# Evictions ahead of the next weight split, and weights split three pieces ahead

## The chip, the cores and the metric

One core of one Trainium2 chip runs the whole program. The metric is device time in microseconds, from three runs of the kernel. One more execution was taken by the hardware profiler; all durations below come from it.

## What is computed

A block of two layer stacks over 256 tokens of width 2048, all in float32. The first stack is an HGRN and an RG-LRU mixer, then an mLSTM mixer, each with a gated embedding (PLE) behind it; the second has two layers of an SSD mixer beside latent attention, cross-attention and a SwiGLU. What matters here is that nearly all time is projections, activations (256 x 2048) times a weight matrix:

```python
u = hn @ e_w_in[j]                      # HGRN, LRU
...
x = x + mixed.astype(x.dtype)
x = x + memory_cross_attention(h, m, w_xq[l], w_xk[l], w_xv[l], ...)
x = x + swiglu(h, w_gate[l], w_up[l], w_down[l]).astype(x.dtype)
```

## The kernel before

**Pieces.** Every weight matrix is streamed in 585 pieces, numbered through the program, mostly 128 x 2048 (1 MB). Some are smaller: the PLE pieces are 128 x 1024. SyncE's queue (`sp_stream`) loads piece p into raw buffer `p % RAW` (`w_raw`, four of them) once the low split of piece p - RAW is done.

**Splits.** To keep float32 accuracy on TensorE each piece is split in two. `split_hi` (L438, ScalarE) rounds it to `w_hi`, `split_lo` (L446, VectorE) writes the rest, raw minus `w_hi`, to `w_lo`. There are two sets of `w_hi` and `w_lo`; the split of piece p + 2 waits until TensorE is done with piece p. TensorE (`pe_gemm`) multiplies both halves into PSUM banks `G`: L535 and L536 feature-major ("fm", 32 matmuls a piece), L527 to L529 token-major ("tm", 24 a piece).

**Chunks and evictions.** One to four pieces make a chunk, which accumulates in one of two bank sets. Behind a chunk's last piece it is evicted: for "fm" ScalarE copies one half (`other_half`, L591), VectorE adds the other (L669), scales by the row norm (L677) and, in convolutions, applies the taps (L739, L741). For "tm" ScalarE scales into the arena (L637, L640), or for a gate takes the sigmoid (L646), whereupon VectorE multiplies (L725) and adds to the residual (L727), and ScalarE squares it (L558). Chunks of kind "rescol" are added to the residual by `evac_early` (L659, L662), which already stands in front of the low split.

**Order.** Each engine runs its own program in order; semaphores tie them together. `act_gemm` and `dve_gemm` walk the pieces of a stage: at piece p first the split of p + 2, then `then(p)`, which runs the steps that an agenda holds for this piece (parts of the mixers, such as table preparation, LRU scan, attention, norms), and behind the last piece of a chunk the eviction. The agenda of steps is filled by `begin` from a feed, and by evictions themselves (`finish`). Stages in time: hgrn, lru, e_out_a, e_out_b, ple0, gate0, mlstm, mlstm_gate, o_out, ple1, gate1, then for each of two layers ssd, qk, z, va, out_a, out_b, xq, xkv, xo and three times up and down. At the handovers "hgrn", "lru_scan", "ml_heads" and "xatt0", "xatt1" TensorE, ScalarE and VectorE drain and wait for each other (L779).

Of the kernel before, what the change touches and what calls it, by code (L numbers as in the profile page):

```python
# [31 lines left out]
NT = T // P  # L32
KT = D // P
EPS = 1e-6
RAW = 4
NEG = -1e30
LRU_C = 8.0
TWO_PI = 6.283185307179586
# [96 lines left out]
def build(nc, dram, out_ap):  # L135
    ctx = ExitStack()
    with ctx:
        def sb(name, shape, dt=F32):
            return ctx.enter_context(nc.sbuf_tensor(name, shape, dt))
# [3 lines left out]
        def S(name):  # L143
            if name not in sems:
                sems[name] = ctx.enter_context(nc.semaphore(name))
            return sems[name]
# [3 lines left out]
        xs_, ys_ = sb("x_halves", [P, KT, 2, T], F32R), sb("y_halves", [P, KT, 2, T], F32R)  # L150
        xh, xl, yh, yl = xs_[:, :, 0, :], xs_[:, :, 1, :], ys_[:, :, 0, :], ys_[:, :, 1, :]
        raw = [sb(f"w_raw{i}", [P, 2048]) for i in range(RAW)]
        whi = [sb(f"w_hi{i}", [P, 2048], F32R) for i in range(2)]
        wlo = [sb(f"w_lo{i}", [P, 2048], F32R) for i in range(2)]
        other_half = sb("other_half", [P, 2, T])
        ident = sb("ident", [P, P])
        identb = sb("identb", [P, P], BF16)
# [239 lines left out]
        def wait(eng, s, v):  # L397

            if v > 0:
                eng.wait_ge(s, v)  # L400
# [7 lines left out]
        def sp_stream(sp):  # L408

            def x_part(j):  # L410
                sp.dma_start(x_raw[:, 4 * j:4 * j + 4, :], dram["xT"][:, 4 * j:4 * j + 4, :]).then_inc(S(f"xT_loaded{j}"), 16)

            def x_tokens():
                for t in range(NT):
                    sp.dma_start(res[:, t, :], dram["x"][0, t * P:t * P + P, :]).then_inc(S(f"x_loaded{t}"), 16)

            for name in cuts_of:
                for c in plans[name]:
                    for j in range(c.q):
                        p = c.p + j  # L420
                        if p < RAW:
                            x_part(p)
                        if p == RAW:
                            x_tokens()

                        wait(sp, S("lo_ready"), p - RAW + 1)
                        k, w = piece_shape[p]
                        sp.dma_start(raw[p % RAW][:, 0:k * w], dram[f"s_{name}"][p - first_piece[name], :, 0:k * w]
                                     ).then_inc(S(f"piece_landed{p % RAW}"), 16)

        def split_hi(act, p):

            if p >= PIECES:
                return
            wait(act, S(f"piece_landed{p % RAW}"), 16 * (p // RAW + 1))
            wait(act, S("piece_done"), p - 1)
            n_ = piece_shape[p][0] * piece_shape[p][1]
            act.activation(whi[p % 2][:, 0:n_], raw[p % RAW][:, 0:n_], ACT.Copy).then_inc(S("hi_ready"), 1)  # L438

        def split_lo(dve, p):  # L440

            if p >= PIECES:
                return
            wait(dve, S("hi_ready"), p + 1)
            n_ = piece_shape[p][0] * piece_shape[p][1]
            dve.tensor_tensor(wlo[p % 2][:, 0:n_], raw[p % RAW][:, 0:n_], whi[p % 2][:, 0:n_].bitcast(F32),  # L446
                              ALU.subtract).then_inc(S("lo_ready"), 1)

        agenda = {}
# [38 lines left out]
        def pe_gemm(pe, name, feed=None, laid=None, xt=False):  # L488

            begin(pe, name, feed)  # L490
            for at, c in enumerate(plans[name]):
# [3 lines left out]
                for j in range(c.q):  # L495
                    p = c.p + j
                    wait(pe, S("lo_ready"), p + 1)
                    kn, w = piece_shape[p]
                    hi, lo = (v[p % 2][:, 0:kn * w].rearrange("p (k n) -> p k n", n=w) for v in (whi, wlo))
                    for k in range(kn):  # L500
                        kk = c.kp * j + k
                        first, last = kk == 0, kk == c.kt - 1
# [58 lines left out]
        def act_gemm(act, name, feed=None):  # L561
            begin(act, name, feed)
            then(act, first_piece[name] - 0.5)
            for c in plans[name]:
                for j in range(c.q):
                    split_hi(act, c.p + j + 2)
                    then(act, c.p + j)
                evac_act(act, name, c)

        def evac_act(act, name, c):  # L570
            free = S(f"set_free{c.c % 2}")
# [177 lines left out]
        def dve_gemm(dve, name, feed=None):  # L749
            begin(dve, name, feed)  # L750
            if name[:-1] not in ("qk", "z", "va", "out_a", "out_b"):
                all_out(dve, name)
            then(dve, first_piece[name] - 0.5)
            for c in plans[name]:
                for j in range(c.q):
                    if j == c.q - 1:
                        evac_early(dve, c)
                    split_lo(dve, c.p + j + 2)
                    then(dve, c.p + j)
                evac_dve(dve, name, c)  # L760

        tallies = {}

        def n(eng, name, k=1):

            key = (eng.engine, name)
            tallies[key] = tallies.get(key, 0) + k
            return tallies[key]
# [1441 lines left out]
        def _(act):  # L2210
# [12 lines left out]

            act.wait_ge(S("first_const"), 32)
            quad(0)
            for p in range(2):
                split_hi(act, p)
                quad(p + 1)
            act.wait_ge(S("eps_set"), 1)
# [2 lines left out]
                act.wait_ge(S("const"), CONSTS)  # L2232
                prep_act(act)

            act_gemm(act, "hgrn", {0: [lambda: quad(3)], 2: [squares], 3: [lambda: n(act, "fm_full")], 6: [prep]})
            handover(act, "hgrn")
            act_gemm(act, "lru", between(hgrn_act(act), HGRN_STEPS))
            handover(act, "lru_scan")
# [66 lines left out]
        def _(dve):  # L2305
# [13 lines left out]

            dve.wait_ge(S("first_const"), 32)  # L2320
            quad(0)
            for p in range(2):
                split_lo(dve, p)
                quad(p + 1)

# [1 line left out]
                dve.wait_ge(S("const"), CONSTS)  # L2327
                prep_dve(dve)

            dve_gemm(dve, "hgrn", {0: [lambda: quad(3)], 2: [stats], 3: [lambda: row_dve(dve)], 6: [prep]})  # L2330
            handover(dve, "hgrn")
            dve_gemm(dve, "lru", between(hgrn_dve(dve), HGRN_STEPS))
            handover(dve, "lru_scan")
# [160 lines left out]
```

## Time and profile before

| | |
|---|---|
| median of 3 runs | 3806.07 us (3805.93 to 3813.15) |
| profiled execution | 3805.58 us, its span 3803.8 us |
| TensorE matmuls busy | 3562.6 us, 94% |
| VectorE busy | 2114.1 us, 56% |
| ScalarE busy | 1704.2 us, 45% |
| mean granted TensorE clock | 0.974 |
| loaded from HBM | 623.88 MB, 165 GB/s over the span |

Busy times are sums over instructions of an engine. The granted clock is a share of full speed: 1.00 is 2.4 GHz, 0.50 is 1.2 GHz. In a timeline row stand start, length, engine, line, operation, output and inputs; in brackets the idle time of the engine just before, and what ended it. A letter q behind an engine's name means its sequencer.

### The profile page before, as it was taken

To read this page: it belongs to the slowest core of one execution; us is meant where nothing else is said; L and a number is where in the kernel's file an instruction comes from. 1 tells how busy PE (TensorE), PEld (TensorE's weight loads), DVE (VectorE), ACT (ScalarE), POOL (GpSimd) and SP (SyncE) were. 2 spreads that over 40 slices of the span, in tenths; PEclk is the share of its full clock that TensorE was granted. 3 is DMA by queue.
4 is the path that set the end of the run, shared out by engine and by line. 5 is a ranking of instruction groups with operands and counts; after the bars stand their busy time and mean duration, and the time that the engine had idled before them with its cause. 6 is when DMAs were issued, how large, how long until landed. Compare 5 with 4: busy or idle time off the path is not lost.

```text
span 3803.8 us, 43339 instructions
## 1 busy us (share of the span) xinstructions
PE 3562.6 (94%) x18526; PEld 3022.3 (79%) x18526; DVE 2114.1 (56%) x2180; ACT 1704.2 (45%) x1977; POOL 18.8 (0%) x34
## 2 busy tenths in 40 slices
PE   6997899999899996997999999999889799999999
PEld 5886677878777785886888888888778688888887
DVE  4467556644555754555555555566555465555454
ACT  4433454345444454454443443444545354344343
POOL 0000000000000000000000000000000000000000
PEclk9998999999999998999999999999989999999999
DMA  6543354554455432443555555554325355555554
GB/s 221 188 145 133 136 181 163 179 177 157 149 192 169 161 133 100 137 164 113 186 188 192 185 192 190 186 176 161 122 97 176 104 177 187 189 188 188 189 188 155
DMA packets 88240, 628.78 MB, mean 165 GB/s; under 512 B 9984, under 2 KB 10224, under 8 KB 13168
## 3 DMA queue, kind: packets, MB, share of 16 engines
q1 hardware_dynamic: 85104, 611.75, 47.1%
q0 software_dynamic: 2944, 14.26, 1.1%
q8 instruction: 146, 2.39, 0.3%
q14 instruction: 46, 0.38, 0.0%
HBM read 623.88 MB, written 2.10 MB: 165 GB/s over the span
## 4 chain that ended last, share of the span: by engine, by line
PE 82%; DVE 10%; ACT 5%; issue 2%; DMA 1%; DVEq 0%; SPq 0%; POOL 0%; ACTq 0%
PE G L535 24%; PE G L536 12%; PE G L527 12%; PE G L529 12%; PE G L528 12%; DVE w_lo L446 4%; ACT w_hi L438 3%; DVE arena L741 1%; PE G L519 1%; PE G L520 1%; PE G L521 1%; PE M L794 1%; PE M L1121 1%; DMA w_raw<-in_s_hgrn 0%; PE M L1168 0%
## 5 line engine op out<-in xcount | busy, mean ns | idle before, releaser
L446 DVE TENSOR_TENSOR w_lo<-w_raw,w_hi 128x2048 fp32r<-128x2048 f32 (+1 forms) x585 | 1328.7, 2271 | 1435.7 <-ACT w_hi L438 1435.4
L438 ACT ACTIVATE w_hi<-w_raw 128x2048 fp32r<-128x2048 f32 (+1 forms) x585 | 1111.0, 1899 | 1812.1 <-PE G L536 932.2
L535 PE MATMUL G<-x_halves,w_hi 128*128 128x512 f32 x4256 | 1522.6, 402 | 41.9 <-DVE w_lo L446 33.9
L536 PE MATMUL G<-x_halves,w_lo 128*128 128x256 f32 x4256 | 1199.9, 282 | 0.0
L535 PEld LDWEIGHTS G<-x_halves,w_hi 128*128 128x128 f32 x4256 | 806.3, 189 | 243.7 <-issue 21.5
L536 PEld LDWEIGHTS G<-x_halves,w_lo 128*128 128x128 f32 x4256 | 810.2, 190 | 0.8
L527 PE MATMUL G<-w_hi,y_halves 128*128 128x512 f32 x1776 | 702.2, 395 | 48.0 <-DVE w_lo L446 21.1
L528 PE MATMUL G<-w_lo,y_halves 128*128 128x512 f32 x1776 | 694.8, 391 | 0.0
L529 PE MATMUL G<-w_hi,y_halves 128*128 128x512 f32 x1776 | 694.1, 391 | 0.0
L527 PEld LDWEIGHTS G<-w_hi,y_halves 128*128 128x128 f32 x1776 | 335.6, 189 | 123.1 <-issue 34.0
L529 PEld LDWEIGHTS G<-w_hi,y_halves 128*128 128x128 f32 x1776 | 335.4, 189 | 70.9
L528 PEld LDWEIGHTS G<-w_lo,y_halves 128*128 128x128 f32 x1776 | 335.6, 189 | 67.8
L527 PE MATMUL G<-w_hi,x_halves 128*128 128x512 f32 x448 | 176.2, 393 | 4.3 <-DVE w_lo L446 2.9
L529 PE MATMUL G<-w_hi,x_halves 128*128 128x512 f32 x448 | 174.5, 389 | 0.0
L528 PE MATMUL G<-w_lo,x_halves 128*128 128x512 f32 x448 | 174.5, 389 | 0.0
L527 PEld LDWEIGHTS G<-w_hi,x_halves 128*128 128x128 f32 x448 | 84.2, 188 | 23.5 <-DVE w_lo L446 4.1
L535 PE MATMUL G<-y_halves,w_hi 128*128 128x512 f32 (+1 forms) x272 | 97.9, 403 | 1.7 <-DVE w_lo L446 1.7
L529 PEld LDWEIGHTS G<-w_hi,x_halves 128*128 128x128 f32 x448 | 84.1, 188 | 17.7
L528 PEld LDWEIGHTS G<-w_lo,x_halves 128*128 128x128 f32 x448 | 84.3, 188 | 17.0
L669 DVE TENSOR_TENSOR arena<-G,other_half 128x512 f32<-128x512 f32 x135 | 91.5, 678 | 7.5 <-ACT other_half L591 6.7
L519 PE MATMUL G<-w_hi,y_halves 128*128 128x256 f32 x256 | 75.8, 296 | 9.9 <-DVE y_halves L1961 9.9
L591 ACT ACTIVATE other_half<-G 128x512 f32<-128x512 f32 (+2 forms) x143 | 82.3, 576 | 1.0 <-ACT ple_in L1569 0.8
(410 smaller groups left out, 2561.0 us busy)
## 6 DMA issues: line engine op xcount, KB each, us to landing
w_raw<-in_s_up SPq DMA_DIRECT2D x176, 1024.0 KB, 4.8
w_raw<-in_s_down SPq DMA_DIRECT2D x88, 1024.0 KB, 4.8
w_raw<-in_s_ssd SPq DMA_DIRECT2D x40, 1024.0 KB, 4.9
w_raw<-in_s_hgrn SPq DMA_DIRECT2D x32, 1024.0 KB, 4.9
w_raw<-in_s_gate SPq DMA_DIRECT2D x32, 1024.0 KB, 4.8
w_raw<-in_s_mlstm SPq DMA_DIRECT2D x32, 1024.0 KB, 4.8
w_raw<-in_s_mlstm_gate SPq DMA_DIRECT2D x32, 1024.0 KB, 4.8
w_raw<-in_s_lru SPq DMA_DIRECT2D x16, 1024.0 KB, 4.8
```

The costliest lines, as they stand in the source:

```text
L438: act.activation(whi[p % 2][:, 0:n_], raw[p % RAW][:, 0:n_], ACT.Copy).then_inc(S("hi_ready"), 1)
L446: dve.tensor_tensor(wlo[p % 2][:, 0:n_], raw[p % RAW][:, 0:n_], whi[p % 2][:, 0:n_].bitcast(F32), ALU.subtract).then_inc(S("lo_ready"), 1)
L519: pe.matmul(o, ah[:, kk, tok], hi[:, k, :], start=first and t == 0, stop=False, **kw)
L520: pe.matmul(o, ah[:, kk, tok], lo[:, k, :], start=False, stop=False, **kw)
L521: mm = pe.matmul(o, al[:, kk, tok], hi[:, k, :], start=False, stop=last, **kw)
L527: pe.matmul(o, ah[:, kk, tok], hi[:, k, :], start=first, stop=False)
L528: pe.matmul(o, ah[:, kk, tok], lo[:, k, :], start=False, stop=False)
L529: mm = pe.matmul(o, al[:, kk, tok], hi[:, k, :], start=False, stop=last)
L535: pe.matmul(o, hi[:, k, f], x2, start=first, stop=False, skip_group_check=True)
L536: mm = pe.matmul(o[:, 0:T], lo[:, k, f], x2[:, 0:T], start=False, stop=last, skip_group_check=True)
L591: act.activation(other_half[0:np_, 0:nb, :], bank_set(c)[0:np_, 0:nb, T:2 * T], ACT.Copy).then_inc(S("half_out"), 1)
L669: dve.tensor_tensor(dst, bank_set(c)[0:np_, 0:nb, 0:T], other_half[0:np_, 0:nb, :], ALU.add).then_inc(S(f"set_free{c.c % 2}"), 1)
```

## The change

Two raw buffers instead of four and three sets of split buffers instead of two, so splits run three pieces ahead of TensorE. At a chunk's last piece the eviction now stands in front of the split, unless the agenda holds a step for that piece on that engine. At the start three pieces are split before the first stage, and the fourth quarter of x (`quad(3)`) is prepared behind the third of them. The five lines of `sp_stream` that place the x loads keep their pieces.

```diff
-RAW = 4
+RAW = 2
+SETS = 3
...
             wait(act, S(f"piece_landed{p % RAW}"), 16 * (p // RAW + 1))
-            wait(act, S("piece_done"), p - 1)
+            wait(act, S("piece_done"), p - SETS + 1)
...
-            act.activation(whi[p % 2][:, 0:n_], raw[p % RAW][:, 0:n_], ACT.Copy).then_inc(S("hi_ready"), 1)
+            act.activation(whi[p % SETS][:, 0:n_], raw[p % RAW][:, 0:n_], ACT.Copy).then_inc(S("hi_ready"), 1)
...
                 for j in range(c.q):
-                    split_hi(act, c.p + j + 2)
+                    early = j == c.q - 1 and (act.engine, c.p + j) not in agenda
+                    if early:
+                        evac_act(act, name, c)
+                    split_hi(act, c.p + j + SETS)
                     then(act, c.p + j)
-                evac_act(act, name, c)
+                if not early:
+                    evac_act(act, name, c)
...
                 for j in range(c.q):
+                    early = j == c.q - 1 and (dve.engine, c.p + j) not in agenda
                     if j == c.q - 1:
                         evac_early(dve, c)
-                    split_lo(dve, c.p + j + 2)
+                    if early:
+                        evac_dve(dve, name, c)
+                    split_lo(dve, c.p + j + SETS)
                     then(dve, c.p + j)
-                evac_dve(dve, name, c)
+                if not early:
+                    evac_dve(dve, name, c)
...
-            for p in range(2):
+            for p in range(SETS):
                 split_hi(act, p)
                 quad(p + 1)
...
-            act_gemm(act, "hgrn", {0: [lambda: quad(3)], 2: [squares], 3: [lambda: n(act, "fm_full")], 6: [prep]})
+            act_gemm(act, "hgrn", {2: [squares], 3: [lambda: n(act, "fm_full")], 6: [prep]})
```

VectorE's start and its `split_lo` change in the same way. Lines below the edits move by a few: L438 becomes L439, L446 L447, L591 L596, L637 L642, L646 L651, L725 and L727 L730 and L732.

The end of the first gate stage on ScalarE, before (L646 the last sigmoid of the stage, L558 the squares, L810 the turned residual of the stage behind it):

```order
L438 ACTIVATE w_hi<-w_raw 128x2048 x2
L646 ACTIVATE G<-G 128x1024
L558 ACTIVATE other_half,small<-residual 128x512 x2
L810 ACTIVATE y_halves<-M,params 128x256 x4
L438 ACTIVATE w_hi<-w_raw 128x2048
```

and after:

```order
L439 ACTIVATE w_hi<-w_raw 128x2048
L651 ACTIVATE G<-G 128x1024
L559 ACTIVATE other_half,small<-residual 128x512 x2
L439 ACTIVATE w_hi<-w_raw 128x2048
L819 ACTIVATE y_halves<-M,params 128x256 x4
```

The second of the two splits has moved behind sigmoid and squares. The same place on VectorE, before:

```order
L446 TENSOR_TENSOR w_lo<-w_raw,w_hi 128x2048 x2
L725 TENSOR_TENSOR arena<-arena,G 128x2x512
L727 TENSOR_TENSOR residual<-residual,arena 128x2x512
L2345 MEMSET arena 128x2x3 x2
L866 TENSOR_REDUCE small<-small 128x2
```

and after:

```order
L447 TENSOR_TENSOR w_lo<-w_raw,w_hi 128x2048
L730 TENSOR_TENSOR arena<-arena,G 128x2x512
L732 TENSOR_TENSOR residual<-residual,arena 128x2x512
L447 TENSOR_TENSOR w_lo<-w_raw,w_hi 128x2048
L2354 MEMSET arena 128x2x3 x2
```

The last low split of the stage has moved behind the two operations that write the residual. The end of the stage "mlstm" on ScalarE, in front of the handover "ml_heads" (L1431 is the first work behind it), before:

```order
L637 ACTIVATE arena<-G,small 128x2x256 x2
L438 ACTIVATE w_hi<-w_raw 128x2048 x4
L637 ACTIVATE arena<-G,small 128x2x256 x2
L1431 ACT_TABLE_LOAD
L1431 ACTIVATE arena<-arena 128x1024 x4
```

and after:

```order
L439 ACTIVATE w_hi<-w_raw 128x2048 x4
L642 ACTIVATE arena<-G,small 128x2x256 x2
L439 ACTIVATE w_hi<-w_raw 128x2048
L1440 ACT_TABLE_LOAD
L1440 ACTIVATE arena<-arena 128x1024 x4
```

The stage's last split has moved behind its last eviction.

## Rows read from the trace of the kernel before

**Rows 1.** Windows: stretch, length, busy time per engine, granted clock, DMA share, GB/s.

```profile
1785.00:2540.00 755.00, 755.00 (x3991) 645.58 (x3990) 407.98 (x306) 316.51 (x260) 1.10 (x2) 1.00 0.55 187
3070.00:3790.00 720.00, 720.00 (x3790) 615.19 (x3789) 381.52 (x266) 292.69 (x218) 2.17 (x3) 1.00 0.55 186
604.70:611.50 6.80, 4.78 (x18) 4.30 (x19) 3.81 (x9) 2.87 (x8) 0.00 (x0) 0.50 0.44 154
```

**Rows 2.** TensorE's waits: us in total, times, longest.

```profile
PE G L535 <- DVE w_lo L446: 35.6, 10, 14.5
...
PE G L527 <- DVE w_lo L446: 24.1, 13, 9.5
...
PE G L527 <- ACT arena L640: 4.0, 4, 1.1
```

**Rows 3.** Timeline of an up stage; last, weight transfers from 3100 to 3790 us.

```profile
1800.16 1.92 ACT L438 ACTIVATE w_hi<-w_raw 128x2048 fp32r<-128x2048 f32 x1 [1.78 <-PE G L536]
...
1802.11 2.29 DVE L446 TENSOR_TENSOR w_lo<-w_raw,w_hi 128x2048 fp32r<-128x2048 f32 x1 [3.35 <-ACT w_hi L438]
...
1811.47 1.92 ACT L438 ACTIVATE w_hi<-w_raw 128x2048 fp32r<-128x2048 f32 x1 [3.22 <-PE G L536]
...
DMA to landing us min/median/max: 4.7/4.8/6.4
```

**Rows 4.** Timeline of the start: VectorE, then TensorE.

```profile
11.98 2.29 DVE L446 TENSOR_TENSOR w_lo<-w_raw,w_hi 128x2048 fp32r<-128x2048 f32 x1
...
26.55 1.67 DVE L2312 SCALAR_TENSOR_TENSOR x_halves<-arena,params,x_halves 128x256 fp32r<-128x256 f32 x4
...
28.28 0.51 PE L535 MATMUL G<-x_halves,w_hi 128*128 128x512 f32 x1 [2.33 <-DVE x_halves L2312]
```

**Rows 5.** Timeline around the preparation of tables.

```profile
82.06 1.89 ACT L438 ACTIVATE w_hi<-w_raw 128x2048 fp32r<-128x2048 f32 x1
...
86.33 0.80 PE L535 MATMUL G<-x_halves,w_hi 128*128 128x512 f32 x1 [11.17 <-DVE w_lo L446]
```

**Rows 6.** Timeline at the end of the LRU scan.

```profile
437.93 2.29 DVE L1752 TENSOR_TENSOR y_halves<-arena,y_halves 128x2048 fp32r<-128x2048 f32 x1 [2.02 <-ACT y_halves L1421]
...
442.57 0.76 PE L527 MATMUL G<-w_hi,y_halves 128*128 128x512 f32 x1 [6.26 <-DVE w_lo L446]
```

**Rows 7.** Timeline at the end of the first gate stage.

```profile
600.03 1.92 ACT L438 ACTIVATE w_hi<-w_raw 128x2048 fp32r<-128x2048 f32 x1 [3.52 <-PE G L529]
601.86 1.01 ACT L646 ACTIVATE G<-G 128x1024 f32<-128x1024 f32 x1
...
604.19 1.21 DVE L725 TENSOR_TENSOR arena<-arena,G 128x1024 f32<-128x1024 f32 x1
605.44 1.22 DVE L727 TENSOR_TENSOR residual<-residual,arena 128x1024 f32<-128x1024 f32 x1
...
606.72 0.47 PE L794 MATMUL M<-ident,residual 128*128 128x128 f32 x1 [3.98 <-DVE residual L727]
```

**Rows 8.** Timeline of the first SSD stage: VectorE, then TensorE.

```profile
1268.85 2.29 DVE L446 TENSOR_TENSOR w_lo<-w_raw,w_hi 128x2048 fp32r<-128x2048 f32 x1
...
1276.28 2.28 DVE L446 TENSOR_TENSOR w_lo<-w_raw,w_hi 128x2048 fp32r<-128x2048 f32 x1
...
1249.26 0.47 PE L535 MATMUL G<-x_halves,w_hi 128*128 128x512 f32 x1 [1.50 <-DVE w_lo L446]
...
1271.19 0.80 PE L535 MATMUL G<-x_halves,w_hi 128*128 128x512 f32 x1 [4.31 <-DVE w_lo L446]
```

**Rows 9.** Timeline at the HGRN handover; last, at a cross-attention.

```profile
216.43 1.25 ACT L637 ACTIVATE arena<-G,small 128x512 f32<-128x512 f32 x2
...
216.56 2.29 DVE L446 TENSOR_TENSOR w_lo<-w_raw,w_hi 128x2048 fp32r<-128x2048 f32 x1 [3.14 <-ACT w_hi L438]
...
218.95 0.80 PE L535 MATMUL G<-x_halves,w_hi 128*128 128x512 f32 x1 [4.43 <-DVEq L779]
...
1718.33 1.00 ACT L640 ACTIVATE arena<-G 128x1024 f32<-128x1024 f32 x1
```

More of the change, by code:

```diff
@@ L152, in build @@
         raw = [sb(f"w_raw{i}", [P, 2048]) for i in range(RAW)]
-        whi = [sb(f"w_hi{i}", [P, 2048], F32R) for i in range(2)]
-        wlo = [sb(f"w_lo{i}", [P, 2048], F32R) for i in range(2)]
+        whi = [sb(f"w_hi{i}", [P, 2048], F32R) for i in range(SETS)]
+        wlo = [sb(f"w_lo{i}", [P, 2048], F32R) for i in range(SETS)]
         other_half = sb("other_half", [P, 2, T])
@@ L420, in sp_stream @@
                         p = c.p + j
-                        if p < RAW:
+                        if p < 4:
                             x_part(p)
-                        if p == RAW:
+                        if p == 4:
                             x_tokens()
@@ L445, in split_lo @@
             n_ = piece_shape[p][0] * piece_shape[p][1]
-            dve.tensor_tensor(wlo[p % 2][:, 0:n_], raw[p % RAW][:, 0:n_], whi[p % 2][:, 0:n_].bitcast(F32),
+            dve.tensor_tensor(wlo[p % SETS][:, 0:n_], raw[p % RAW][:, 0:n_], whi[p % SETS][:, 0:n_].bitcast(F32),
                               ALU.subtract).then_inc(S("lo_ready"), 1)
@@ L498, in pe_gemm @@
                     kn, w = piece_shape[p]
-                    hi, lo = (v[p % 2][:, 0:kn * w].rearrange("p (k n) -> p k n", n=w) for v in (whi, wlo))
+                    hi, lo = (v[p % SETS][:, 0:kn * w].rearrange("p (k n) -> p k n", n=w) for v in (whi, wlo))
                     for k in range(kn):
@@ L2321, in _ @@
             quad(0)
-            for p in range(2):
+            for p in range(SETS):
                 split_lo(dve, p)
@@ L2328, in prep @@
                 prep_dve(dve)
-            dve_gemm(dve, "hgrn", {0: [lambda: quad(3)], 2: [stats], 3: [lambda: row_dve(dve)], 6: [prep]})
+            dve_gemm(dve, "hgrn", {2: [stats], 3: [lambda: row_dve(dve)], 6: [prep]})
             handover(dve, "hgrn")
```

## The prediction

> **What bounds the kernel now.** I read the stretches first: two that together hold 1475 us, most of the feed-forward parts, have TensorE busy from first to last at full clock [rows 1]; nothing that arrives earlier helps there, but a late piece would hurt. Then TensorE's own waits [rows 2]. It waited for a low-half split (`w_lo`, L446) 23 times, 35.6 + 24.1 = 59.7 us. The first, 14.5 us, is the kernel's start. The large ones are 11.2 (preparation of tables), 9.5 and 6.3 (the LRU scan), 1.5 and 4.3 (start of the first SSD stage); what is left is 59.7 - 14.5 - 32.8 = 12.4 us in 17 short waits, one behind nearly every busy chunk of the mLSTM, gate and SSD stages. Their average is 0.7 us. Attention also waits, for ScalarE's arithmetic, but there every piece has a step of its own, so that no eviction moves; I leave it as it is.
>
> **The two loads of the change.** Evictions stand in front only at a chunk's last piece, and both splits and evictions there wait for the same event, the end of that piece on TensorE. So splits start at the times they do now, but for a piece one further ahead; that is worth one piece of TensorE's work, 5.65 us (two splits of an up stage start 11.31 us apart with one between them [rows 3]).
>
> **Third set, two raw buffers.** A transfer now starts when the low split two pieces before it is done. From [rows 3]: the split starts on ScalarE at 1800.16, its low half ends on VectorE at 1802.11 + 2.29 = 1804.40, a transfer lands 4.8 us later, 1809.2, and the next user of that raw buffer starts at 1811.47. That leaves 2.3 us. The slowest landing of the late stages, 6.4 us, still leaves 0.7. The up stage's eviction in front adds the same 0.6 us at both ends. So I cost the lost buffers at nothing; what hides them is the two-piece distance, and if a landing took over 4.8 + 2.3 = 7.1 us, every two pieces would lengthen by the excess.
>
> **Terms, in order of time.**
>
> *Start, -2.4.* Today four weight pieces, x and the residual are all requested at once, and TensorE waits for the last quarter of x until 28.28 [rows 4]. Afterwards only two weight pieces and three quarters of x are asked for before the first low split ends at 11.98 + 2.29 = 14.3. The third piece and the last quarter follow, 1.5 MB. Two 4.8 us landings bound it at 24, one at 19.1; I take 20. Then high split 1.9, low split 2.3 and VectorE's four operations on that quarter, 1.7 [rows 4], end at 25.9: 2.4 us before 28.28. With the later bound they end at 29.8, 1.5 us lost.
>
> *Preparation, -5.1.* TensorE will hold one piece more and go idle 5.65 later. ScalarE comes free at the same 82.06; first the eviction, 0.5, then split 1.9, low split 2.3: the next piece is ready at 86.85 against 86.33 [rows 5]. 5.65 - 0.5.
>
> *LRU, -2.3.* Its two waits end in VectorE's chain, whose low half of y is written at 437.93 + 2.29 = 440.2, and the piece after it needs that y. Now TensorE resumes at 442.57, since a split and an eviction follow [rows 6]. The extra piece fills the first wait but lengthens the second; only 442.6 - 440.2 remains.
>
> *Ends of the two gate stages, -11.0.* Here the order itself counts. At 600.03 ScalarE splits for 1.9 us, then takes the sigmoid (1.01), and VectorE, behind a low split, multiplies and adds (1.21, 1.22); TensorE turns the residual at 606.72, 3.98 us late [rows 7]. With the eviction in front the sum is 600.1 + 1.0 + 1.2 + 1.2 = 603.6, 3.1 us sooner, and the wait shrinks to 0.9. From 604.7 to 611.5 the granted clock was 0.50, with 4.78 us of work in it [rows 1]: at full clock half of that is saved, 2.4. Twice (3.1 + 2.4).
>
> *Short waits, -10.1.* All 17 are under 1.3 us, against 5.65 of lead. In the convolution chunks the low split will stand behind about 5.1 us of eviction, yet is due a piece later, so they still go. From 12.4 I take 0.6 inside the first SSD stage, counted below, and 1.7 that the PLE stages give back: there ScalarE is the limit (TensorE waits for its L640, 4.0 us in 4 waits [rows 2]) and the split in front of the second eviction, today that of a half-size piece, becomes that of a full one: some half of 1.92 us more [rows 3], 0.85 at each of two stages.
>
> *First SSD stage, -2.5.* The 1.5 us wait goes [rows 8]. The 4.31 one moves: VectorE works without a pause there, and a convolution eviction now precedes the split that is due one piece later. Its length is what lies between two low splits, 1276.28 - 1268.85 - 2.29 = 5.1. 5.65 - 5.1 = 0.5 gained, and the 0.6 of a short wait; the sum 2.6 is taken as 2.5. The lowered clock behind it stays.
>
> *Handovers, +4.2.* At the end of four stages all engines wait for each other behind the last split. Now split and eviction overlap: the low split ends 216.56 + 2.29 = 218.85, TensorE starts at 218.95, and ScalarE's two evictions (1.25) have long ended [rows 9]. With the eviction in front the split is 1.2 us later; likewise at the mLSTM heads. At the two cross-attentions the eviction is 1.00 [rows 9], 0.9 each. 2 x 1.2 + 2 x 0.9. The LRU handover keeps its order.
>
> Sum: -2.4 - 5.1 - 2.3 - 11.0 - 10.1 - 2.5 + 4.2 = -29.2. The profiled execution took 3805.6 us (its span 3803.8 and 1.8 around it), so 3776.4; the median of the runs is 0.5 higher, so **3777 us**.
>
> On the clock, rows show that it is at 0.50 behind some waits and not behind others, and that a granted stretch of half clock with full work costs half its length; a wait that I shorten to under 1 us may keep it, one lengthened to 5.6 us (handovers) may cost up to 3.4 more (6.80 at half clock, all of it work). The Trainium skill ("TensorE: Matmul & The Clock Gate", Part 1) says that the observing window runs free and that the same kernel changes clock at different points from run to run; by it the 4.8 us of the gate stages' clock are not safe: without them the sum would be -24.4.
>
> **Rivals.**
>
> *The leads are given back (0.2).* Where VectorE or ScalarE is itself the limit, a piece more in stock is used once and the wait forms again, as computed for the first SSD stage. If that holds of the preparation and all short waits too, only start, LRU and gate ends stay: -2.4 - 2.3 - 11.0 + 4.2 = -11.5, 3794.5. For it: VectorE's rows that follow without a pause [rows 8]. Against: most short waits stand alone among stretches without any.
>
> *More than computed (0.1).* The 4.31 us wait disappears with the half clock behind it (about 3) and the preparation's clock recovers: -8 more, 3769.
>
> *No measurable change (0.05).* Start loses 1.5 us instead of winning 2.4, the gate ends lose their clock, handovers cost 3.4 more each at two places, and short waits form again: 1.5 - 5.1 - 2.3 - 6.2 - 2.5 + 4.2 + 6.8 = -3.6, 3802.5.
>
> *Slower (0.07).* Two raw buffers are too few. Two pieces are on their way or waiting where there were four. If landings exceed 7.1 us in the always-busy stretches, TensorE stalls by the excess every 11.3 us, some 130 times in 1475 us; a mean of 7.4 would cost 39 us and turn -29 into +10, 3816; below 7.3 the change still wins. The rows speak against it: 4.8 median, 6.4 at most there. The Trainium skill ("DMA: Bandwidth & Descriptors", Latency and other measured facts) gives HBM access as 0.2 us on average and 2 us at high load; 1.8 more on 4.8 would be an estimated 6.6, inside the limit by 0.5. By that rule the up stages would still run full, but a convolution stage, where VectorE's low split is late already, would not.
>
> **How the numbers follow.** My forecast has 0.58. Below 0.2% (7.6 us) the runs can't tell a change from none, so I count faster below 3798.5: 0.58 + 0.2 + 0.1 = 0.88, less 0.02 for mixtures: 0.86; within 0.07; slower 0.07. The range for 8 in 10 reaches from 3764 (the larger gain and 4 for the start and clock) to 3797 (the leads given back and the start's lost bound of 4).
>
> **What would show it.** After the change TensorE's waits for `w_lo` should add up to some 25 us (start 14, preparation 6, SSD 4); the wait for the residual at both gate ends 0.9 instead of 3.98, with no half clock; the waits at the HGRN and mLSTM handovers 5.6 instead of 4.43; the feed-forward stretches still full; `w_raw` landings still 4.8. I am wrong if ScalarE's row for the high split shows waits for `w_raw` with TensorE idle behind them, or if the w_lo waits stay near 45 us outside the start.

## The result: 14.8 us faster, half of what was forecast

The kernel after takes 3795.60 us (median of 6 runs, 3794.20 to 3798.42), the kernel before 3810.43 (median of 6, 3805.93 to 3814.39). The ratio is 0.9963, with a 95% interval of 0.9950 to 0.9976: faster, by 14.8 us. The forecast was 29 us and 3777. The two profiled executions stand only 7.2 us apart (3805.58 and 3798.42), since that of before is among the fastest of its kernel and that of after is the slowest of its own; so I use the traces for where time went, and medians for how much.

**The feed-forward parts** are as full as in [rows 1]: 754.55 of 755.00 us and 700.00 of 700.00. The end of the first gate stage ran at half clock before [rows 1], and does not now. Each SSD stage has a stretch at half clock behind a wait that is new, while the one behind the 4.31 us wait of [rows 8] (0.50 from 1270.30 to 1277.10 before) is gone; the mean granted clock is 0.972 against 0.974. These are windows of the kernel after (stretch, length, busy time of PE, PEld, DVE, ACT and POOL, granted clock, DMA share, GB/s):

```profile
1785.00:2540.00 755.00, 754.55 (x3988) 645.26 (x3987) 411.96 (x307) 311.43 (x256) 1.10 (x2) 1.00 0.55 187
3070.00:3770.00 700.00, 700.00 (x3690) 598.37 (x3690) 374.09 (x255) 285.65 (x214) 1.45 (x2) 1.00 0.56 190
596.00:602.80 6.80, 5.99 (x38) 5.37 (x38) 3.59 (x7) 6.01 (x10) 0.00 (x0) 1.00 0.10 40
1236.70:1243.50 6.80, 4.18 (x14) 3.70 (x15) 6.66 (x10) 1.91 (x1) 0.00 (x0) 0.50 0.50 164
2550.80:2557.60 6.80, 5.65 (x17) 4.84 (x18) 6.62 (x9) 0.00 (x0) 0.00 (x0) 0.50 0.72 247
```

**TensorE's waits** in the kernel after (us in total, times, longest). The 23 waits for `w_lo` of [rows 2] have become six, and none of the 17 short ones is left:

```profile
PE M L1305 <- ACT arena L1535: 53.0, 8, 7.5
PE G L536 <- DVE w_lo L447: 31.1, 5, 14.6
...
PE M L861 <- DVE diag L899: 8.8, 2, 5.5
...
PE G L528 <- ACT arena L645: 5.6, 2, 3.2
...
PE G L528 <- DVE y_halves L830: 4.8, 2, 2.4
...
PE G L528 <- DVE w_lo L447: 3.9, 1, 3.9
```

The six are the start (14.6), the preparation (6.72), the LRU scan (3.94), the first SSD stage (2.83 and 1.50) and, new, the second SSD stage (5.45). The attention row was 50.0 us before and is 53.0. The rows for `diag` (2.7 before) and for `y_halves` L830 (2.5 before) have grown as well. None of these was in the forecast, and the waits for `w_lo` add up to 35.0 us where it had some 25.

**ScalarE's waits for raw weights** are the second surprise. Before the change, its high split waited for a transfer once in the whole kernel, 1.4 us. In the kernel after (the same view, ScalarE):

```profile
ACT w_hi L439 <- DMA w_raw<-in_s_ssd: 66.1, 17, 7.2
ACT w_hi L439 <- DMA w_raw<-in_s_gate: 34.1, 11, 5.7
```

Over all stages it waits for a transfer 54 times, 187.5 us. The prediction had named this as a sign of being wrong, if TensorE stood idle behind it; in the SSD stages it does, as shown below.

The usual transfer takes as long as before, only the slowest take longer. From issue to landing in the first SSD stage, and from 3100 to 3790 us (minimum, median, maximum; before 4.7/4.9/5.9 and 4.7/4.8/6.4):

```profile
DMA to landing us min/median/max: 3.9/4.9/7.2
...
DMA to landing us min/median/max: 4.6/4.9/7.1
```

**What came as forecast.** The first gate stage ends with the wait of 0.81 us (0.9 was forecast) in place of 3.98, with full clock behind it. ScalarE, VectorE and TensorE, to be read against [rows 7]:

```profile
593.24 1.01 ACT L651 ACTIVATE G<-G 128x1024 f32<-128x1024 f32 x1 [3.46 <-PE G L530]
...
594.27 1.22 DVE L730 TENSOR_TENSOR arena<-arena,G 128x1024 f32<-128x1024 f32 x1 [1.82 <-ACT G L651]
595.53 1.23 DVE L732 TENSOR_TENSOR residual<-residual,arena 128x1024 f32<-128x1024 f32 x1
...
596.81 0.44 PE L803 MATMUL M<-ident,residual 128*128 128x128 f32 x2 [0.81 <-DVE residual L732]
```

The HGRN handover, 4.43 us in [rows 9], is 5.53 (5.6 forecast), the preparation 6.72 instead of the 11.17 of [rows 5], and the end of the LRU scan 8.98 instead of the 6.26 of [rows 6], after a first wait that fell from 9.5 to 3.9:

```profile
216.67 0.79 PE L536 MATMUL G<-x_halves,w_hi 128*128 128x512 f32 x1 [5.53 <-DVEq L788]
...
87.19 0.77 PE L536 MATMUL G<-x_halves,w_hi 128*128 128x512 f32 x1 [6.72 <-DVE w_lo L447]
...
439.85 0.80 PE L528 MATMUL G<-w_hi,y_halves 128*128 128x512 f32 x1 [8.98 <-DVE y_halves L1761]
```

**Where it was lost: the SSD stages.** These are ScalarE, VectorE and TensorE of the kernel after, in the second SSD stage (start, duration, what; idle time before it and what ended it):

```profile
2539.38 1.92 ACT L439 ACTIVATE w_hi<-w_raw 128x2048 fp32r<-128x2048 f32 x1 [5.49 <-DMA w_raw<-in_s_ssd]
2541.32 1.28 ACT L1491 ACT_TABLE_LOAD   x1
2542.61 1.15 ACT L1491 ACTIVATE arena<-arena 128x512 f32<-128x512 f32 x2
2543.67 0.58 ACT L596 ACTIVATE other_half<-G 128x512 f32<-128x512 f32 x1
...
2532.26 4.49 DVE L447 TENSOR_TENSOR w_lo<-w_raw,w_hi 128x2048 fp32r<-128x2048 f32 x2
2544.28 0.69 DVE L674 TENSOR_TENSOR arena<-G,other_half 128x512 f32<-128x512 f32 x1 [7.54 <-ACT other_half L596]
...
2549.52 4.49 DVE L447 TENSOR_TENSOR w_lo<-w_raw,w_hi 128x2048 fp32r<-128x2048 f32 x2
...
2551.95 0.76 PE L536 MATMUL G<-x_halves,w_hi 128*128 128x512 f32 x1 [5.45 <-DVE w_lo L447]
```

Read it from the bottom. TensorE waited 5.45 us for the low split of 2549.52. That split stood behind an eviction with its convolution, 2544.28 to 2549.6, and VectorE had sat idle for 7.54 us before it, although the split's own input had been ready since 2541.30. What VectorE waited for was ScalarE's half of the same eviction (`other_half`, 2543.67). The test for "early" asks whether a step is due at this piece *on this engine*: ScalarE has one (the SiLU of L1491, with its table load), VectorE has none. So one eviction is late on ScalarE and early on VectorE, and VectorE waits in front of its split for work that ScalarE has put behind its own. ScalarE in turn was late because its split had waited 5.49 us for a landing: the transfer left only at 2534.57, behind the first of the two low splits of 2532.26. Two causes meet in one wait: the disagreement, and the transfer.

The first SSD stage has the same disagreement: ScalarE has a step (the squares of the residual) in front of its half of the eviction, VectorE has none and is early. VectorE waits 7.32 us, and TensorE 2.83 us for the low split behind it:

```profile
1224.95 0.69 DVE L674 TENSOR_TENSOR arena<-G,other_half 128x512 f32<-128x512 f32 x1 [7.32 <-ACT other_half L596]
...
1227.99 0.47 PE L536 MATMUL G<-x_halves,w_hi 128*128 128x512 f32 x1 [2.83 <-DVE w_lo L447]
```

I went on to test which of the two counts.

### The profile page after: what moved, and what is told of

Same layout as the page of the kernel before. It is cut to its first block, busy times and chain, and to the rows that moved or that the text cites. A ratio compares the mean times of both kernels' runs of the same rounds, so it can differ in the third digit from the quotient of the medians.

```text
span 3796.6 us, 43338 instructions
## 1 busy us (share of the span) xinstructions
PE 3563.5 (94%) x18526; PEld 3027.7 (80%) x18526; DVE 2120.7 (56%) x2180; ACT 1704.0 (45%) x1977; POOL 18.8 (0%) x34
## 4 chain that ended last, share of the span: by engine, by line
PE 84%; DVE 8%; ACT 4%; DMA 2%; issue 1%; DVEq 0%; ACTq 0%; POOL 0%; POOLq 0%
PE G L536 24%; PE G L528 13%; PE G L530 13%; PE G L529 13%; PE G L537 12%; DVE w_lo L447 3%; ACT w_hi L439 2%; PE G L520 1%; PE G L521 1%; PE G L522 1%; DMA w_raw<-in_s_ssd 1%; PE M L803 1%; PE M L1130 1%; PE M L1177 0%; PE M L1305 0%
## 5 line engine op out<-in xcount | busy, mean ns | idle before, releaser
L447 DVE TENSOR_TENSOR w_lo<-w_raw,w_hi 128x2048 fp32r<-128x2048 f32 (+1 forms) x585 | 1326.7, 2271 | 1206.8 <-ACT w_hi L439 1206.5
L439 ACT ACTIVATE w_hi<-w_raw 128x2048 fp32r<-128x2048 f32 (+1 forms) x585 | 1109.3, 1898 | 1362.9 <-PE G L530 614.5
L596 ACT ACTIVATE other_half<-G 128x512 f32<-128x512 f32 (+2 forms) x143 | 84.4, 590 | 338.6 <-PE G L537 337.7
```

The costliest lines, as they stand in the source:

```text
L439: act.activation(whi[p % SETS][:, 0:n_], raw[p % RAW][:, 0:n_], ACT.Copy).then_inc(S("hi_ready"), 1)
L447: dve.tensor_tensor(wlo[p % SETS][:, 0:n_], raw[p % RAW][:, 0:n_], whi[p % SETS][:, 0:n_].bitcast(F32), ALU.subtract).then_inc(S("lo_ready ...
L596: act.activation(other_half[0:np_, 0:nb, :], bank_set(c)[0:np_, 0:nb, T:2 * T], ACT.Copy).then_inc(S("half_out"), 1)
```

## The experiments

All are timed in 5 rounds against the kernel before; ratio and interval are to that. Most ratios are known to 0.13 or 0.17%, 5 to 6 us; runs of different batches are compared through the kernel before beside them, and differences of 3 us between two variants are not clear of that. "Late" means behind the split, "early" in front of it.

**Splits three ahead alone.** The kernel after, every eviction late:

```
- early = j == c.q - 1 and (act.engine, c.p + j) not in agenda
+ early = False                    # the same on VectorE
```

> Three split sets and two raw buffers, but every eviction stays behind the split, as in the kernel before. Theory (a piece more of lead is what empties the short waits; the order of evictions adds little): the sum of matrix gaps falls as in the kernel after, the gate ends keep their gain, and the waits that the kernel after gained (5.45 us in the second SSD stage, 1.46 us more at each attention start) are absent, since ScalarE and VectorE keep the same order. Time about 12 to 18 us under the kernel before. Rival (the order of the evictions is what gave the gain): within 5 us of the kernel before.

Measured 3779.74 us against 3807.82: ratio 0.9927 (0.9915 to 0.9940), 28.1 us faster. The third set with two raw buffers is worth the whole gain forecast for both parts together, and the early evictions of the change cost 13 us net. The expectation had the size too low (12 to 18 us) and was wrong on the gate ends: they don't keep their gain, because the order makes it. The wait for the residual is back at 4.0 us each, while the norm's diagonal costs 4.9 and not 8.8:

```profile
PE M L1305 <- ACT arena L1535: 50.1, 8, 7.5
...
PE M L803 <- DVE residual L732: 8.0, 2, 4.0
...
PE M L861 <- DVE diag L899: 4.9, 2, 3.3
```

With the evictions late, the same two raw buffers also make ScalarE wait much less for the SSD stages' pieces, 19.5 us where the kernel after has 66.1:

```profile
ACT w_hi L439 <- DMA w_raw<-in_s_ssd: 19.5, 8, 4.9
```

**Early evictions alone.** The kernel after with `RAW = 4`, `SETS = 2` and the opening of before.

> Evictions in front of the split, with two split sets and four raw buffers as before. Theory (lead is what counts): the weight split stands behind the eviction with only two pieces of lead, so waits of TensorE for w_lo grow, above all behind the convolution evictions of 5 us; 5 to 25 us slower than the kernel before. Rival (the order gave the gain): 5 to 15 us faster.

Measured 3932.72 us, ratio 1.0331 (1.0317 to 1.0345): 125 us slower, five times the upper end I expected. With two sets the piece behind an early eviction is the very next one that TensorE needs. The waits for `w_lo`, 59.7 us in [rows 2], are 146:

```profile
PE G L536 <- DVE w_lo L447: 88.5, 24, 14.6
PE G L528 <- DVE w_lo L447: 57.5, 24, 9.5
```

That is 86 of the 125 us. The mean granted clock fell as well, from 0.974 to 0.964, and the runs do not divide the rest.

**Two raw buffers alone.**

```
- RAW = 4                          # in the kernel before
+ RAW = 2                          # the x loads keep their pieces
```

> The kernel before with two raw buffers in place of four and nothing else: the price of the lost buffers by itself. A split done two pieces ahead then leaves one piece time of 5.6 us for a landing of 4.7 to 6.6 us. If landings cost something: waits of ScalarE for w_raw in the SSD and gate stages, and 3 to 15 us slower than the kernel before. If the raw buffers are slack: within 2 us of it.

Measured 3808.20 us against 3807.82, ratio 1.0004 (0.9995 to 1.0013): no difference. Some landings are felt by ScalarE, but hardly by TensorE; its waits for `w_lo` are 36.6 + 23.9 = 60.5 us against 59.7. In the order of before, two raw buffers are enough.

```profile
ACT w_hi L438 <- DMA w_raw<-in_s_ssd: 11.2, 3, 4.1
```

**One decision for both engines.** The kernel after, with the set of early evictions noted when ScalarE's program is written:

```
- early = j == c.q - 1 and (dve.engine, c.p + j) not in agenda
+ early = j == c.q - 1 and (dve.engine, c.p + j) not in agenda and c.c in early_on_act
```

> The kernel after, but VectorE takes an eviction early only where ScalarE does. Theory (the waits gained come from an eviction that is early on VectorE and late on ScalarE, so that VectorE's splits stand behind ScalarE's half of it): the 5.45 us wait and its half clock in the second SSD stage go (6.9 us), the two attention starts go from 7.20 back towards 5.74 us; about 8 to 10 us under the kernel after, 23 to 25 under the kernel before. Rival (the landing of raw pieces in two buffers makes these waits): less than 2 us from the kernel after.

Measured 3779.77 us, ratio 0.9927 (0.9914 to 0.9939): 28.0 us under the kernel before, 13 more than the kernel after gave, where 8 to 10 were expected. The 5.45 us wait of the second SSD stage is gone (one of 1.6 us stands a little further on) and the attention row is back at 50.1. In the first SSD stage the waits for `w_lo` are gone too, and the one for the norm's diagonal is 3.4 instead of 5.5. By the table of leads below, the two SSD stages gain 7.0 and 6.4 us on the kernel after. At the same place ScalarE's split still waits for its landing, even longer, but VectorE now splits first and evicts afterwards, so that nothing is late:

```profile
2526.66 1.92 ACT L439 ACTIVATE w_hi<-w_raw 128x2048 fp32r<-128x2048 f32 x1 [5.60 <-DMA w_raw<-in_s_ssd]
...
2528.61 2.29 DVE L447 TENSOR_TENSOR w_lo<-w_raw,w_hi 128x2048 fp32r<-128x2048 f32 x1 [4.68 <-ACT w_hi L439]
2531.56 0.69 DVE L677 TENSOR_TENSOR arena<-G,other_half 128x512 f32<-128x512 f32 x1 [0.66 <-ACT other_half L599]
```

Over both SSD stages ScalarE waits for transfers as much as in the kernel after:

```profile
ACT w_hi L439 <- DMA w_raw<-in_s_ssd: 68.1, 19, 5.6
```

The edit changes VectorE alone. ScalarE still goes early where it did, and its early eviction in front of the memory norm of each cross-attention still costs 1.15 us.

**A third raw buffer.** I took no new memory for it: 2048 columns of the arena lie unused from the second PLE stage to piece 18 of the first SSD stage, and from the second up stage of the first layer to piece 18 of the second SSD stage. There the pieces take turns over three buffers, the one used longest ago first:

```
+ raw.append(arena[:, 10240:12288])
...
+ three = any(first_piece[a] <= p < first_piece[b] + 18 for a, b in (("ple1", "ssd0"), ("up01", "ssd1")))
+ i = min(range(3 if three else 2), key=lambda k: last[k])
```

> The kernel after with a third raw buffer, laid into a free part of the arena, from the second PLE stage to the middle of the first SSD stage and from the second up stage of the first layer to the middle of the second SSD stage; nothing else differs. Theory (in the second SSD stage the split of VectorE stands behind an eviction that is late on ScalarE; ScalarE itself was late because its split waited up to 7.2 us for a landing): if the landing starts it, the 5.45 us wait and the 5.54 us wait for the norm's diagonal shrink or go, 5 to 12 us under the kernel after. Rival (the order of the evictions alone makes them): less than 2 us under the kernel after.

Measured 3781.45 us against 3809.24, ratio 0.9925 (0.9911 to 0.9938): 27.8 us faster, 13 more than the kernel after, slightly over the 5 to 12 expected. Here VectorE still waits for ScalarE's half of that eviction, but ScalarE is in time, because its split waits for TensorE to release the set and no longer for a transfer. ScalarE, then VectorE:

```profile
2524.86 1.92 ACT L447 ACTIVATE w_hi<-w_raw 128x2048 fp32r<-128x2048 f32 x1 [3.73 <-PE G L545]
...
2529.77 0.69 DVE L682 TENSOR_TENSOR arena<-G,other_half 128x512 f32<-128x512 f32 x1 [5.93 <-ACT other_half L604]
```

In both SSD stages together, its split waits for a transfer twice (the third buffer stands under the name of the arena):

```profile
ACT w_hi L447 <- DMA w_raw<-in_s_ssd: 4.9, 1, 4.9
...
ACT w_hi L447 <- DMA arena<-in_s_ssd: 1.3, 1, 1.3
```

So my rival to the disagreement is as true as the disagreement. Taking either away removes the wait (with the third buffer, 1.4 us of it stay).

**Both repairs.**

> All evictions early where both engines take them early, with the third raw buffer: the two repairs of the kernel after together. Each alone gave 13 to 14 us against the kernel after. If one and the same wait needs both causes (a split late by its landing, and an eviction early on VectorE alone behind it), either repair removes it and both together give about 16 to 19 us, 3776 to 3780 us. If they are separate losses, the sum: 27 us, near 3768 us.

Measured 3770.20 us against 3806.43, ratio 0.9905 (0.9889 to 0.9922): 36.2 us under the kernel before, 21.4 more than the kernel after gave. That lies between the two expectations (16 to 19, and 27). Against the kernel after, the two repairs gave 13.2 and 13.0 by themselves, 26.2 in sum, so 5 us are common to both. In the traces most of the common part is at one piece, that behind the 5.45 us wait: there the lead over the kernel after grows by 8.3 us with the one decision, by 6.6 with the third buffer and by 8.2 with both. The rest is separate at least in part: the two attention starts move with the decision alone (1.5 us at the first), and the first SSD stage gains 7.0 us by the decision, 4.1 by the buffer and 9.8 by both. In the second PLE stage the decision gives 1.5 us, the buffer 2.9, and both together 2.9.

**Early in the gate stages alone.** The kernel after, and early only if `name in ("gate0", "gate1")`.

> Splits three pieces ahead as in the kernel after, evictions in front of the split in the two gate stages alone. Theory (lead and early evictions do separate work: the first empties the short waits and gives 28 us, the second only shortens the ends of the two gate stages, by 5.7 us each against splits alone, and costs elsewhere): 36 to 40 us under the kernel before, near 3769 us. Rival (the 5.7 us are given back in the stages behind, where the next bound waits): within 3 us of splits alone, 3777 to 3783 us.

Measured 3772.33 us against 3809.24, ratio 0.9903 (0.9890 to 0.9917): 36.9 us faster, as expected. Against the splits alone it is 8.8 us more (36.9 - 28.1). It is also 22.1 us more than the kernel after gives, so that in all other stages, taken together, the early order costs.

**Gates, and two more stages.** As before, with the value stage and the last two chunks of the attention's z stage early too.

> As the one before, with evictions early in the value stage and in the last two chunks of the z stage of the attention too, where the trace of one decision stands 1.3 and 0.7 us before that of splits alone, twice each. Theory: another 3 to 5 us, near 3765 us. Rival (those steps only move a wait along the attention, whose chain over ScalarE and VectorE is what ends it): the same as gates alone within 1.5 us.

Measured 3772.90 us, ratio 0.9904 (0.9890 to 0.9917): the same as gates alone, not the 3 to 5 us more of the theory. The time is the rival's; that a wait only moves along the attention is its explanation, which I have not traced.

**Gates early, with two sets and four raw buffers.**

> The kernel before (two split sets, four raw buffers) with evictions early in the two gate stages alone. Theory (an early eviction needs the third set: with two pieces of lead the split behind it is late): the gate ends gain up to 5 us each, and each of the eight evictions puts a wait for w_lo in its place; between 8 us faster and 20 us slower, most likely 5 to 15 us slower. Rival (the order gives its share without the third set): 8 to 12 us faster.

Measured 3827.03 us, ratio 1.0047 (1.0035 to 1.0060): 17.8 us slower, inside the wide bounds and above the likely ones. Six of the eight gate evictions put 3.67 us of waiting before the next piece; ScalarE, VectorE and TensorE at one of them:

```profile
535.44 0.63 ACT L559 ACTIVATE other_half<-residual 128x512 bf16<-128x512 f32 x1 [2.54 <-DVE residual L732]
...
536.68 3.69 ACT L439 ACTIVATE w_hi<-w_raw 128x2048 fp32r<-128x2048 f32 x2
...
538.61 4.49 DVE L447 TENSOR_TENSOR w_lo<-w_raw,w_hi 128x2048 fp32r<-128x2048 f32 x2 [3.20 <-ACT w_hi L439]
...
540.96 0.50 PE L528 MATMUL G<-w_hi,x_halves 128*128 128x512 f32 x1 [3.67 <-DVE w_lo L447]
```

The chunk's squares on ScalarE wait for VectorE's residual, and the splits wait behind them. The same edit gives 8.8 us with a third set and costs 17.8 without it.

**The rest of the first SSD stage.** What TensorE still waits for there, with gates alone, is above all the diagonal of the norm, 2.8 us. Three kernels: gates with the third buffer; gates with the norm's reciprocal and diagonal one piece earlier on VectorE (`feed[2] = [attn0_sums, attn0_scales]`); gates with both.

> Early evictions in the gate stages alone, with the third raw buffer over the same stretches. Theory (the landings still cost at the first SSD stage, 2.81 us in front of the norm's row, and in the second PLE stage): 2 to 5 us under gates alone, 3767 to 3770 us. Rival (with the evictions late nothing waits behind a landing any more, so the buffer has nothing left to give): within 1.5 us of gates alone.

> Gates alone, with the reciprocal and the diagonal of the first SSD stage's norm one piece earlier on VectorE, in front of a split that waits for a landing instead of behind it. Theory (the 2.8 us wait for the diagonal is VectorE standing at a split whose raw piece has not landed, with the square root long there): 2 to 5 us under gates alone, the wait for the diagonal under 1 us. Rival (the sums themselves come late): no change within 1 us.

> Both of the two before together. If landing and place are two causes of one wait, together they give no more than the larger alone, 2 to 5 us under gates alone; if they are separate, the sum, 4 to 8 us, near 3765 us.

Measured against 3806.96: 3767.05 (ratio 0.9894, 0.9877 to 0.9910), 3773.57 (0.9911, 0.9896 to 0.9925) and 3765.34 (0.9888, 0.9873 to 0.9903). Against gates alone the buffer gives 3.0 us by the medians, which is not clear of noise, and 5.7 by the profiled executions. The earlier place gives nothing by itself, where 2 to 5 us were expected: the wait for the diagonal is gone, and waits for an eviction and for a low split stand in its place. TensorE's waits from 1195 to 1300 us, with gates alone first, then with the earlier place:

```profile
PE M L861 <- DVE diag L899: 2.8, 1, 2.8
...
PE G L536 <- DVE arena L674: 1.3, 2, 0.9
```

```profile
PE G L536 <- DVE arena L674: 2.7, 3, 1.5
...
PE G L536 <- DVE w_lo L447: 1.0, 1, 1.0
```

The last of the three is the fastest kernel: 41.6 us under the kernel before, about 27 more than the change as it was made. It is 4.7 us under gates alone, which fits both of its expectations (2 to 5, and 4 to 8), so whether landing and place are one cause or two stays open.

**The lead by stage.** By how many us TensorE finishes the last piece of a stage sooner than in the kernel before (one profiled execution each):

```
                      hgrn  gate0  gate1  ssd0   out_b0  xkv0+   down02  ssd1    xo1+    last
kernel after           3.4    6.7   17.7   21.2    19.9   17.4    17.4    11.3     7.2     7.2
splits alone           5.3   10.6   19.3   26.7    25.8   25.8    25.8    27.4    25.8    25.8
one decision           4.8    9.4   22.0   32.5    32.7   30.2    30.2    30.5    26.8    26.8
third raw buffer       3.5    9.6   23.9   31.5    30.1   27.5    27.5    29.3    24.2    24.2
both repairs           5.5   11.2   25.5   38.8    38.4   35.9    35.9    38.9    35.9    35.9
gates alone            5.7   11.6   24.0   34.0    33.5   33.4    33.4    35.1    33.5    33.5
gates, third, earlier  6.2   11.0   25.3   39.2    39.2   39.1    39.1    40.7    39.2    39.2
early, two sets       -2.7  -22.7  -66.8  -81.5   -83.6  -87.9   -94.4  -116.2  -125.4  -126.3
```

(`out_b0` ends in front of the cross-attention of the first layer; `xkv0+` and `xo1+` are the first piece behind each cross-attention; `down02` is the end of the first layer.) One piece past the second gate stage, the kernel after has a lead of 23.1 us; the forecast, if all the short waits are counted ahead of that point, had 2.4 + 5.1 + 2.3 + 11.0 + 10.1 - 2.4 = 28.5. So 5 us are missing up to there, in one profiled execution each, and some 16 us (23.1 - 7.2) go behind it, where a small gain was forecast: 2 in the first SSD stage, 6 of them in the second, 4 from there to the cross-attention of the second layer, and 4 from the end of the first SSD stage to the first cross-attention.

## Why the prediction was wrong

The direction was right (chance 0.86), and 3795.60 lies inside the range of 3764 to 3797, near its edge. The size was wrong by half: 14.8 us for 29.2. Two steps failed, and both are statements of a single sentence.

**"Evictions and splits wait for the same event, so splits start at the times they do now."** This is the step that failed first. For ScalarE's evictions it holds. VectorE's eviction waits for ScalarE's part of it instead. Where both engines are early that part comes at once (1.82 us at the first gate end), and the feed-forward stages stayed full. In the SSD and attention stages ScalarE has a step at some of those pieces where VectorE has none, and its half comes late: VectorE sat idle for 7.32 and 7.54 us in front of its splits. Repairing this alone gave 13 us. I had written that in the attention every piece has a step of its own, and took that to hold on both engines; the attention starts grew from 5.74 to 7.20 us each. The step had to be read on each engine apart.

**"I cost the lost buffers at nothing."** I took the distance from an up stage, where 2.3 us were free, and carried it to all others. By themselves the lost buffers do cost nothing (1.0004). Together with early evictions they don't: VectorE does an eviction, then two low splits without a pause (2532.26, 4.49 us for two, above), so the two transfers leave 2.2 us apart (2534.57 and 2536.77) and not one piece apart, and ScalarE's next split stands waiting for the first of them. A third buffer alone gave 13 us. My fourth rival was this mechanism; I had placed it in the feed-forward parts and made it depend on landings over 7.1 us. There the maximum was 7.1 and TensorE stayed full. It came in the SSD stages, at a usual landing in the second (2534.57 to 2539.36, 4.8 us) and a longer one in the first (1227.87 to 1234.22, 6.4 us).

The Trainium skill ("DMA: Bandwidth & Descriptors", Latency and other measured facts) gives an HBM access as 0.2 us on average and 2 us at high load. The prediction concluded from it that up stages would run full and a convolution stage would not, and that is where the loss came. In the first SSD stage the trace is near that size: landings of 4.9 us at the median and 7.2 at most, 2.3 more. Over the whole program it is not: from 60 to 3790 us the kernel before already had 4.8 and 8.5, 3.7 more. And in the second SSD stage a usual landing was enough to hurt.

**The terms one by one.** *Start and preparation*: 7.5 forecast, 3.4 at the end of the HGRN stage in the kernel after and 5.3 to 6.5 with late evictions there. The start itself came as forecast, 2.6 us for 2.4, but 1.8 of it are gone behind the first norm, where the granted clock from 41 to 49 us is 0.57 instead of 0.79. The preparation's wait is 4.45 us shorter (5.1 forecast) and brings 3.1 of lead. *LRU*: the two waits fell from 15.7 to 12.9 us, 2.8 for 2.3 forecast. *Gate ends*: 11.0 forecast; the wait fell by 3.2 at both, and the lead grows by 5.4 us at each, 10.8 in all. *Short waits*: all 17 went, as forecast. The PLE stages gave back more than the 0.85 each: the second had a wait of 3.2 us and lost 3.7 of lead there, and the third buffer returns 2.9 of them. *First SSD stage*: 2.5 to be gained, and 2.0 lost: the 4.31 us wait did go, but the 1.50 one, which was to go, became 2.83, another of 1.50 is new, and the norm's diagonal, which had cost nothing there, became a wait of 5.54. These are ScalarE, VectorE and TensorE in the kernel after:

```profile
1230.15 0.29 ACT L878 ACTIVATE small<-small,eps 128x2 f32<-128x2 f32 x1 [3.43 <-DVE small L2379]
...
1234.24 1.91 ACT L439 ACTIVATE w_hi<-w_raw 128x2048 fp32r<-128x2048 f32 x1 [3.32 <-DMA w_raw<-in_s_ssd]
...
1236.18 2.29 DVE L447 TENSOR_TENSOR w_lo<-w_raw,w_hi 128x2048 fp32r<-128x2048 f32 x1 [6.07 <-ACT w_hi L439]
1238.39 0.16 DVE L891 RECIPROCAL small<-small 128x2 f32<-128x2 f32 x1
...
1239.32 0.58 PE L861 MATMUL M<-diag,one 128*128 128x128 f32 x1 [5.54 <-DVE diag L899]
```

The square root is done at 1230.44. The reciprocal, 0.16 us of work, stands behind a low split that waits for a landing, until 1238.39. With three pieces of lead, every step of VectorE that is tied to a piece stands behind the split of a *later* piece than before. I counted what a late split does to TensorE, and not what it does to the small steps behind it. The lead alone is the smaller part: with splits alone this wait is 1.6 us. The rest comes with the early evictions. Behind the eviction of 1224.95 two low splits follow at once, the transfers leave at 1227.87 and 1230.07, and they land after 6.4 and 6.6 us. *Handovers*: 5.53, 5.53 and twice 0.85 more, within 0.1 of the forecast; at each cross-attention the lead falls by more, 1.4 us. *Not counted*: an early eviction on ScalarE in front of the memory norm (1.15 us more, twice), the two attention starts (1.46, twice) and the second SSD stage.

The forecast of 29.2 is near what the splits alone gave (28.1), but not for its reasons. The sum contains 11.0 for gate ends that the splits alone don't give, and their short waits and SSD stages gave more than was forecast.

**The clock.** I took 4.8 us for half clock at the gate ends. It went away where the wait fell to 0.81, and also behind the 4.31 us wait, where I had written that it stays. It turned up at the two new waits: at 1236.7 with 4.18 us of work in it and at 2550.8 with 5.65, which at full clock would be half, 2.1 and 2.8. The Trainium skill ("TensorE: Matmul & The Clock Gate", Part 1) says that such changes need not come at the same point in each run; here both began within waits of 5.5 us, and one profiled execution of each kernel doesn't tell more.

## What to carry to other kernels

Where two engines share the work of one item, decide its place in the order once, for both. An engine that takes its part early while the other is late does not work ahead but waits, in front of everything behind it. A reserve has to be sized in the stage that bunches the requests, not in the longest one: the same two buffers cost nothing in one order and 13 us in another. And an order that is worth 9 us in two stages is no reason to use it in all: test it by stage, and only where a further piece of lead pays for it.

## What the runs showed of the hardware that I had not expected

- Two buffers instead of four under a stream of 1 MB pieces, 4.9 us each from issue to landing, made no measurable difference in the order of before (0.9995 to 1.0013).
- Transfers of 1 MB that leave 2.2 us apart can both land later: after 6.4 and 6.6 us (1227.87 and 1230.07) and 6.1 and 6.3 us (2551.83 and 2554.03) in the kernel after, against a median of 4.9. The pair of 2534.57 and 2536.77 took 4.8 and 5.5.
- The price of one piece of lead is very uneven: early evictions cost 125 us with two split sets and 13 with three.
- A landing took up to 7.2 us in an SSD stage and 7.1 in the feed-forward parts of the kernel after (medians 4.9), with TensorE full in the latter; the same view of before showed 6.4 at most there [rows 3]. Elsewhere in the kernel before it was up to 8.5.
